# Product-key expert layer: the second expert table streamed whole and multiplied densely, in three passes over token thirds, instead of gathered

## The chip, the cores and the metric

The kernel runs on one core of a Trainium2 chip. The metric is the time of the core in microseconds (us) for one launch, as the median of the runs; lower is better. TensorE is called PE, VectorE DVE, ScalarE ACT, GpSimd POOL and SyncE SP, as in the profile.

## The reference, cut to what matters

One layer of a decoder for 1024 prompt tokens and 32 sample tokens (T = 1056), all in float32. Attention and a short convolution come first; then the expert layer, which the change is about:

```python
D_MODEL = 1024; PEER_HEADS = 8; N_KEYS = 128; N_EXPERTS = 128 * 128; PEER_TOPK = 16
def block(xblk):                                   # 256 tokens
    q = (xblk @ wq).reshape(PEER_BLOCK, PEER_HEADS, 2, D_HALF)
    sc = jnp.einsum('thpc,hpnc->thpn', q, keys)    # two sets of 128 keys
    s_top, i_top = lax.top_k(sc, PEER_TOPK)
    cand = s_top[:, :, 0, :, None] + s_top[:, :, 1, None, :]
    cand_idx = i_top[:, :, 0, :, None] * N_KEYS + i_top[:, :, 1, None, :]
    best, pos = lax.top_k(cand, PEER_TOPK)         # both reshaped to 256 per head
    experts = jnp.take_along_axis(cand_idx, pos, axis=-1)
    gates = jax.nn.softmax(best, axis=-1)
    act = gelu(jnp.einsum('thkd,td->thk', u_tab[experts], xblk))
    return jnp.einsum('thk,thkd->td', gates * act, v_tab[experts])
```

Each token picks 16 experts in each of 8 heads, 128 in all. An expert is one row of 1024 in `peer_u` (its dot product with the token goes through the gelu) and one row in `peer_v` (which is added up with the weight). Both tables have 16384 rows, 67.1 MB each. Afterwards the result is gated, added to the residual and normalised.

## The kernel before

**Units.** The tokens are cut into 33 groups of 32. A unit is one group and four of the eight heads, so that the 128 partitions hold 4 heads x 32 tokens; there are 66 units (`UNITS`), eight to a tile of 128 tokens. In unit `n`, POOL gathers for each of the 16 chosen experts a row per partition out of `peer_u` (`gather_u`, L518; 128 rows of 4 KB in one indirect DMA) into a ring of 8 buffers, and DVE forms the dot products with the token (`dots`, L1558, in eight pairs), which PE has spread over the partitions (`replicate`, L767, once for each group). Between the pairs of dots DVE picks the experts of the next unit (`top`, L1495 to L1552, six parts). ACT does the gelu (L1163) and the exp of the softmax (L1126), DVE makes the weights (`weight`, L1569, at the end of the unit), ACT scales a selector by them (L1171), and in the next unit PE sums the gathered rows of `peer_v` (`gather_v`, L529; `weigh`, L855), four at a time in its four column groups. ACT takes the sum of a group (L1181), `combine` (L865) puts four groups together, and DVE and ACT finish a tile (`gated`, L1580 to L1585; `normed`, L1592; square sum and square root, L898 and L900), SP stores it and loads the next residual.

**Pieces.** Only three tiles of the prompt and the sample tokens go through attention before the first unit. The rest of the layer for the other five tiles is cut into `PIECES`, which a list, `gaps()`, puts into the four quarters of the first 20 units, by loads that are written out by hand (`LOAD`, `FIT`, `MOST`): transposes `X`, queries `Q` and scores `W` of tiles 1 and 2, input projection `I` and convolution, attention `S`, `P`, `V`, output projection `H0`, `H1`, and the transposed result `T`. Every engine walks through the same list in its own order. The queries and scores of tiles 3 and up are made unit by unit from unit 22 on (`queries`, L825; `scores`, L836), with the whole query weight resident.

**Queues.** All gathers are issued by POOL and share one queue; SP issues the scores, residuals and outputs, ACT the weights of the pieces and the stores. The order on each engine is the order of its program; waits are on semaphores. DVE's dots wait for their gather (`u_ld`), gathers of U for the dots that free the ring (`dots_done`), gathers of V for the weighing that frees theirs (`pv_done`).

Of the kernel before, what the change touches and what calls it, by code (L numbers as in the profile page):

```python
# [35 lines left out]
VB = 4  # L36
NV = TOPK // VB
VBUFS = RING // VB
# [30 lines left out]
AFTER = [("UT", 0), ("K", 0), ("K", 1), ("K", 2)]  # L69


def woven():
# [10 lines left out]
    return parts + [("T", TT - 1)]  # L83
# [12 lines left out]
LOAD = {"T": 2, "X": 2, "Q": 7, "W": 2, "VN": 1, "KN": 1, "UT": 1, "S": 2, "P": 2, "V": 2, "H0": 7, "H1": 7}  # L96
FIT, MOST = 9, (1, 3, 2, 1)


def gaps():  # L100

    out, i = [[[], [], [], []]], WB
    while i < len(PIECES):
        step = [[], [], [], []]
        for gap, most in zip(step, MOST):
            load = 0
            while i < len(PIECES) and len(gap) < most:
# [16 lines left out]

def build(nc, a, out):
    ctx = ExitStack()
    with ctx:
# [8 lines left out]
        h2T_d = nc.dram_tensor("h2T_d", (PT, 128, D), f32, kind="Internal").ap()  # L136
        sc_d = nc.dram_tensor("sc_d", (FIRST, 128, 2 * NK), f32, kind="Internal").ap()
# [3 lines left out]
        def R(off, *shape, p=128):  # L141
# [10 lines left out]
        Vr = R(8192, RING, D)  # L152
# [48 lines left out]
        vecS = [R(18688 + D * i, D, p=NSAMP) for i in range(3)]  # L201
        x1B, h2B, h2Tst = [R(49312, D), R(25088, D)], R(48288, D), [R(50336, KT, 128), R(26112, KT, 128)]

        wq = R(18688, KT, PH * 256)
        scb = [R(35488 + 256 * i, 2, NK) for i in range(2)]
        dsel = [R(36000 + 512 * i, TOPK, GT) for i in range(2)]
        h2r = R(37024, KT, 128)
        Yp, x2b, g2v, gfv = (R(38048 + D * i, D) for i in range(4))
# [4 lines left out]
        qT4 = [R(45216 + 2048 * i, 2 * PH, 128) for i in range(2)]  # L213
        g2s = R(49312, D, p=NSAMP)
        fjunk = [R(43168, D), R(44192, D), R(50336, D)]

        h2TS = sb("h2TS", [128, KT, NSAMP])
        ident, sel = sb("ident", [128, 128]), sb("sel", [128, NSAMP])
# [6 lines left out]
        cwn = sb("cwn", [3 * CT, 128])  # L225
        cT = sb("cT", [128, KT, 9])
# [14 lines left out]
        ef = sb("ef", [128, 2, TOPK])  # L241
# [16 lines left out]
            idx_ready exp_done dots_done gelu_done w_ready diag_ready pv_done y_ev y_sum fin_rd fin_ss  # L258
            y_out pe_cmb rep_done h2r_ev out_st g1_ld pe_qn qn_ev pe_sn sn_ev""".split()
# [6 lines left out]
        h2T_st = [sem(f"h2T_st{i}") for i in range(2)]  # L266
# [39 lines left out]

        def take(sem_of, count):
            return sem_of[count % 3], 16 * (count // 3 + 1)


        @block.sync
        def _(sp):
# [95 lines left out]
            for m in (7, 8):  # L408
                load_scores(m)
# [1268 lines left out]
```

## Time and profile before

| | |
|---|---|
| median of 3 runs | 3462.53 us |
| lowest and highest run | 3441.45 and 3462.71 us |
| span of the profiled execution | 3224.8 us |
| busy: PE, DVE, ACT, POOL | 1839.0, 2027.8, 707.4, 2054.1 us |
| bytes moved by DMA | 1228.50 MB, mean 381 GB/s |

The span reaches from the first to the last instruction of one profiled execution; the time of a run has more around it. A busy time is the union of an engine's instructions; PE's are pipelined, their ends modelled, so that a matmul's length is more than its distance from the next. In the slices of the page, each digit is a tenth of busy share in a fortieth of the span. "idle before" a group is time that its engine stood, put down to the one that released it.

### The profile page before, as it was taken

The numbers are of one execution on the slowest core, as the hardware profiler recorded it, in microseconds if no ns is written. First come the engines' busy times: TensorE is split into PE (matmuls) and PEld (weight loads), VectorE is DVE, ScalarE is ACT, GpSimd is POOL, SyncE is SP. The second block draws the span as 40 slices with busy tenths as digits, with TensorE's granted clock in tenths as the row PEclk, the third lists the DMA queues.
The fourth block names the chain that finished last, engine by engine and source line by source line (L and its number), as shares of the span: only waits on it lengthen the run. The fifth ranks groups of instructions, "written<-read, shape, count | busy, mean of one in ns | idle before, by whom it ended". The sixth has DMA issues, their size and how long they took to land.

```text
span 3224.8 us, 31532 instructions
## 1 busy us (share of the span) xinstructions
PE 1839.0 (57%) x9976; PEld 857.3 (27%) x9976; DVE 2027.8 (63%) x5131; ACT 707.4 (22%) x1970; POOL 2054.1 (64%) x2211
## 2 busy tenths in 40 slices
PE   6987756776646776464444444444444444545533
PEld 2455543333322322242111122111122111222200
DVE  2336746666668777567666766666666766676663
ACT  2122122112213322022222222112222222222111
POOL 1233647666756656577777777777777677777774
PEclk8999888888867787686767666666766776666656
DMA  9827999999999999999999999999999999999997
GB/s 346 261 76 276 367 374 399 410 409 411 410 344 374 381 375 408 406 409 410 409 406 403 407 405 404 408 404 409 403 404 408 404 405 406 405 407 403 403 409 279
DMA packets 393188, 1228.50 MB, mean 381 GB/s; under 512 B 54563, under 2 KB 104719, under 8 KB 389678
## 3 DMA queue, kind: packets, MB, share of 16 engines
q0 software_dynamic: 305728, 1109.92, 86.9%
q1 hardware_dynamic: 46314, 75.12, 6.7%
q10 hardware_dynamic: 40980, 41.44, 3.9%
q8 instruction: 79, 1.29, 0.2%
q14 instruction: 87, 0.71, 0.1%
HBM read 1211.31 MB, written 16.04 MB: 381 GB/s over the span
## 4 chain that ended last, share of the span: by engine, by line
POOL 30%; DMA 29%; DVE 14%; issue 13%; PE 11%; DVEq 2%; ACTq 1%; ACT 1%; SPq 0%; POOLq 0%
DMA arena<-in_peer_u,eid 22%; POOL arena L518 15%; POOL arena L529 15%; DVE arena L1558 8%; DMA arena<-in_peer_v,eid 5%; PE PS L725 3%; PE PS L855 2%; DMA arena<-in_w_ada 1%; DVE arena L1547 1%; PE PS L697 1%; PE PS L668 1%; ACTq L959 1%; DVE arena L1542 1%; DVE ef L1550 1%; PE PS L685 1%
## 5 line engine op out<-in xcount | busy, mean ns | idle before, releaser
L1558 DVE CUSTOM_DVE_ANT_0 arena<-arena,PS 128x1024 f32<-128x1024 f32 x1056 | 1244.9, 1217 | 795.2 <-DMA arena<-in_peer_u,eid 774.3
L855 PE MATMUL PS<-arena 128*32 128x512 f32 x4224 | 825.9, 921 | 1079.0 <-DMA arena<-in_peer_v,eid 1054.6
L518 POOL DMA_INDIRECT arena<-in_peer_u,eid x1056 | 995.8, 943 | 486.6 <-issue 296.4
L529 POOL DMA_INDIRECT arena<-in_peer_v,eid x1040 | 979.9, 942 | 485.1 <-issue 288.3
L855 PEld LDWEIGHTS PS<-arena 128*32 128x32 f32 x4224 | 165.2, 145 | 1556.2 <-issue 1544.3
L1171 ACT ACTIVATE arena<-sel,wgt 128x32 f32<-128x32 f32 x1056 | 231.0, 307 | 34.9 <-DVE wgt L1569 34.4
L685 PE MATMUL PS<-arena 128*128 128x256 f32 (+1 forms) x576 | 179.4, 468 | 12.7 <-DVE arena L1401 12.7
L825 PEld LDWEIGHTS PS<-arena 128*128 128x128 f32 x1280 | 154.9, 202 | 49.1 <-issue 49.1
L825 PE MATMUL PS<-arena 128*128 128x128 f32 x1280 | 162.6, 288 | 0.0
L1159 ACT ACTIVATE arena<-PS 128x256 f32<-128x256 f32 x42 | 16.1, 383 | 666.9 <-PE PS L836 666.9
L1154 ACT ACTIVATE arena<-PS 128x256 f32<-128x256 f32 (+1 forms) x48 | 17.1, 357 | 655.4 <-PE PS L825 655.4
L685 PEld LDWEIGHTS PS<-arena 128*128 128x128 f32 x576 | 115.1, 206 | 103.2 <-issue 47.5
L725 PE MATMUL PS<-arena 128*128 128x416 f32 x288 | 116.5, 552 | 6.4 <-DMA arena<-in_w_in 4.1
L767 PE MATMUL PS<-ident,arena 128*128 128x128 f32 x264 | 52.2, 363 | 84.6 <-DVE act L1558 84.5
L697 PE MATMUL PS<-arena 128*128 128x512 f32 (+1 forms) x192 | 89.9, 623 | 10.0 <-ACT arena L1054 10.0
L1558 DVE DVE_READ_ACCUMULATOR2_ANT act<- 128x1 f32 x1056 | 87.3, 83 | 0.0
L1163 ACT ACT_TABLE_LOAD x66 | 84.7, 1283 | 1.1
L1126 ACT ACT_TABLE_LOAD x62 | 79.5, 1283 | 2.7 <-ACT arena L1054 1.2
L865 PE MATMUL PS<-arena,sel 128*32 128x512 f32 x132 | 74.8, 695 | 1.2 <-ACT arena L1181 1.2
L725 PEld LDWEIGHTS PS<-arena 128*128 128x128 f32 x288 | 55.8, 203 | 58.9 <-issue 53.2
L767 PEld LDWEIGHTS PS<-ident,arena 128*128 128x128 f32 x264 | 41.9, 188 | 97.3 <-issue 97.3
L1569 DVE SCALAR_TENSOR_TENSOR wgt<-gex,grec,gel 128x16 f32<-128x16 f32 x66 | 15.6, 237 | 73.1 <-ACT gel L1163 72.5
(241 smaller groups left out, 1954.1 us busy)
## 6 DMA issues: line engine op xcount, KB each, us to landing
arena<-in_w_ada SPq DMA_DIRECT2D x24, 1024.0 KB, 11.4
arena<-in_peer_u,eid POOLq DMA_INDIRECT x1056, 11.0
arena<-in_peer_v,eid POOLq DMA_INDIRECT x1056, 7.5
arena<-in_peer_wq ACTq DMA_DIRECT2D x10, 1024.0 KB, 11.3
arena<-in_peer_wq SPq DMA_DIRECT2D x4, 2048.0 KB, 41.1
arena<-in_w_in SPq DMA_DIRECT2D x14, 512.0 KB, 9.3
arena<-in_w_in ACTq DMA_DIRECT2D x14, 512.0 KB, 15.6
arena<-in_x_prompt ACTq DMA_DIRECT2D x8, 512.0 KB, 7.9
```

Of the source, the lines that this page charges most:

```text
L518: po.indirect_dma_start(out=Ur[:, k % RING, :], out_offset=None, in_=a["peer_u"], in_offset=bass.IndirectOffsetOnAxis(ap=eid[m % 4][:, k:k ...
L529: po.indirect_dma_start(out=Vr[:, k % RING, :], out_offset=None, in_=a["peer_v"], in_offset=bass.IndirectOffsetOnAxis(ap=eid[m % 4][:, k:k ...
L685: last = mm(PS[:, 6 + half, 0:hi - lo], winB[pos % 3][:, k, :], hTB[:, k, lo:hi], start=k == 0, stop=k == KT - 1)
L697: last = mm(PS[0:r, 6 + half, :], zq[n][:, k, :], wout[:, k, half * 512:(half + 1) * 512], start=k == 0, stop=k == KT - 1)
L725: last = mm(PS[:, pos % 4, 0:NA], win[pos % 4][:, k, :], hT[:, k, :], start=k == 0, stop=k == KT - 1)
L767: last = pe.transpose(PS[:, 4 + k // 4, (k % 4) * 128:(k % 4 + 1) * 128], h2r[:, k, :], ident[:, :])
L825: last = mm(PS[:, 6, half * r:(half + 1) * r], wq[:, k, c * 128:(c + 1) * 128], rhs[:, k, :], start=k == 0, stop=k == KT - 1)
L855: last = mm(PS[j * GT:(j + 1) * GT, half, :], dsel[m % 2][:, k, :], rows[:, k % RING, half * 512:(half + 1) * 512], start=m % 2 == 0 and q ...
L1126: act_(gex[:, par, :], best[:, par, :], ACT.Exp, bias=nbest[:, par, :], accum_out=gsum[:, par:par + 1]).then_inc(s["exp_done"], 1)
L1163: act_(gel[:, m % 2, :], act[:, m % 2, :], ACT.Gelu).then_inc(s["gelu_done"], 1)
L1171: last = act_(dsel[par][:, k, :], sel[:, :], ACT.Copy, scale=wgt[:, par, k:k + 1])
L1558: last = ve.tensor_tensor_reduce(out=Ur[:, k % RING, :], in0=Ur[:, k % RING, :], in1=hP, scale=1.0, scalar=0.0, op0=ALU.mult, op1=ALU.add, ...
```

## The change

The gathers of `peer_v` go. Instead the weights of a group are spread out into a dense table, stored to DRAM, and the whole of `peer_v` is multiplied by it.

- **Spreading.** An expert is a pair of keys (i, j). DVE transposes pair and weights of two units (`turn`), so that the partitions hold 8 heads x 16 choices and the columns the 32 tokens. For four tokens at a time (a batch, eight to a group, four to a unit) DVE compares the first key with the numbers 0 to 127 (`compare`), ACT scales that by the weight, forms the one-hot of the second key by a square and a relu (`one_hot`), and PE multiplies the two (`spread`: contraction over 128 choices, 128 x 128 results for a token). ACT takes the result from PSUM (`take_spread`) and stores 2.1 MB for each group to `W_d`. Batch `batch(n, q)` of step n and quarter q lies three steps behind the unit.
- **The dense part.** A chunk is one tile of 128 tokens and `GI` = 8 values of the first key, that is 1024 experts: `chunk` does 8 x 2 matmuls of 512 columns with spread weights (0.52 MB from `W_d`, `load_spread`) as the stationary side and rows of `peer_v` (8 x 0.52 MB, `load_rows`, shared by the three tiles of a set) as the moving side. The sum over the 16 chunks of a tile is kept in SBUF (`Yacc`) and put back by two identity matmuls. The three `SETS` of three tiles each stream all of `peer_v`: 144 chunks.
- **Order.** `chunk_places` gives chunks to the first three quarters of steps 28 to 42, 52 to 66 and 71 to 85, the last chunk of each tile to the third quarter of steps 44 to 46, 68 to 70 and 87 to 89. A step is a unit as long as there are units (66); after that steps hold only chunks and the last batches. The loop has 91 steps.
- **The rest.** All pieces get denser (`FIT`, `MOST`): those up to `T` fill steps 0 to 14. The queries and scores of tiles 3 and up become pieces too (`G`, 16 of them in steps 16 to 19, for all five tiles and the samples at once; `E`, scores stored to `sc_d`, steps 20 and 21). `h2T` stays in SBUF. `weight` of a unit moves behind the fourth pair of dots of the next one.

The diff, cut to its core:

```diff
-VB = 4
...
-VBUFS = RING // VB
+NQ = 4
+QB = GT // NQ // 2
+NBATCH = 2 * NQ
+GI = 8
+NIG = NK // GI
+SETS = ((0, 1, 2), (3, 4, 5), (6, 7, 8))
+START = (28, 52, 70)
+WBUFS = 3
...
-FIT, MOST = 9, (1, 3, 2, 1)
+LOAD = {"T": 2, "X": 2, "Q": 7, "W": 2, "VN": 1, "KN": 1, "UT": 1, "S": 2, "P": 2, "V": 2, "H0": 7, "H1": 7, "G": 9, "E": 6}
+FIT, MOST = 13, (2, 3, 3, 1)
...
+CHUNKS = [(st, ig, t) for st in range(len(SETS)) for ig in range(NIG) for t in SETS[st]]
...
+        if c == 0 or CHUNKS[c - 1][0] != st:
+            n, q = max(n + 1, START[st]), 0
+        if c in FINAL:
+            n, q = n + 1, 2
+        at.append((n, q))
+        if c not in FINAL:
+            n, q = (n + 1, 0) if q == 2 else (n, q + 1)
...
+def batch(n, q):
+    return NQ * n + q - 3 * NQ
...
+        sc_d = nc.dram_tensor("sc_d", (UNITS, 128, 2 * NK), f32, kind="Internal").ap()
+        W_d = nc.dram_tensor("W_d", (GROUPS, 128, NK * GT), f32, kind="Internal").ap()
...
+            def load_spread(c):
+                _, ig, t = CHUNKS[c]
+                g0, g1 = 4 * t, min(4 * t + 4, GROUPS)
+                for p in range(2):
+                    sp.wait_ge(w_st[p], 16 * ((g1 - 1 - (g1 - 1 - p) % 2) // 2 + 1))
+                sp.dma_start(Wc[c % WBUFS][:, 0:g1 - g0, :],
+                             W_d[g0:g1, :, ig * GI * GT:(ig + 1) * GI * GT].rearrange("g p c -> p g c")).then_inc(wc_ld[c % WBUFS], 16)
+            def load_rows(v):
+                for b in range(GI):
+                    e = (v % NIG * GI + b) * NK
+                    sp.dma_start(vslot(v, b), a["peer_v"][e:e + NK, :]).then_inc(vg_ld[v % 2], 16)
...
+                for c in [CHUNK_AT[n, q] for q in range(NQ) if (n, q) in CHUNK_AT]:
+                    st, ig, t = CHUNKS[c]
+                    if c:
+                        sp.wait_ge(s["pe_den"], c)
+                    if ig == 0 and t == SETS[st][0]:
+                        if st == 0:
+                            sp.wait_ge(s["piece_ev"], EV[len(PIECES)])
+                            load_rows(0)
+                        load_spread(c)
+                        load_spread(c + 1)
+                    if c + 2 < len(CHUNKS) and CHUNKS[c + 2][0] == st:
+                        load_spread(c + 2)
+                    if t == SETS[st][0] and st * NIG + ig + 1 < len(SETS) * NIG:
+                        load_rows(st * NIG + ig + 1)
...
-            for n in range(UNITS - 1):
...
-                        gather_v(n - 1, q)
...
+            for n in range(UNITS):
+                for b in range(NU):
+                    gather_u(n, b)
...
+                if kind == "G":
...
+                    for k in range(KT):
+                        lhs = wqA[(2 * PH - 3 + h) % 3][:, k, half * 128:(half + 1) * 128]
+                        mm(PS[:, 6, :], lhs, zfour[:, :, k, :], start=k == 0, stop=k == KT - 1)
+                        mm(PS[:, 7, 0:128], lhs, zq[PT - 1][:, k, :], start=k == 0, stop=k == KT - 1)
+                    for k in range(KT):
+                        last = mm(PS[:, 7, 128:128 + NSAMP], wqA[(2 * PH - 3 + h) % 3][:, k, half * 128:(half + 1) * 128], h2TS[:, k, :],
+                                  start=k == 0, stop=k == KT - 1)
...
+            def spread(k):
+                i = k % NBATCH
+                pe.wait_ge(s["oh_done"], k + 1)
+                if k >= 2:
+                    pe.wait_ge(s["w_ev"], k - 1)
+                for j in range(QB):
+                    last = mm(PS[:, 2 + k % 2, j * NK:(j + 1) * NK], ohA[k % 2][:, j, :], ohB[k % 2][:, j, :], start=True, stop=True)
+                last.then_inc(s["pe_spr"], 1)
+            def chunk(c):
+                st, ig, t = CHUNKS[c]
+                v, r, bank = st * NIG + ig, rows_of(t), 6 * (c % 2)
+                spread_w = Wc[c % WBUFS].rearrange("p g (t i) -> p (g t) i", i=GI)
+                if c == 1:
+                    pe.wait_ge(s["piece_ev"], EV[len(PIECES)])
+                if c - 2 in FINAL:
+                    pe.wait_ge(s["fin_rd"], FINAL[c - 2] + 1)
+                elif c >= 2:
+                    pe.wait_ge(s["y_ev"], LEFT[c - 1])
+                if ig:
+                    pe.wait_ge(s["y_ev"], LEFT[c - len(SETS[st]) + 1])
                     for half in range(2):
...
+                        mm(PS[0:r, bank + half, :], ident[0:r, 0:r], Yacc[place_of(t)][0:r, half * 512:(half + 1) * 512], start=True, stop=False)
+                pe.wait_ge(wc_ld[c % WBUFS], 16 * (c // WBUFS + 1))
+                if t == SETS[st][0]:
+                    pe.wait_ge(vg_ld[v % 2], 16 * GI * (v // 2 + 1))
+                for b in range(GI):
+                    for half in range(2):
+                        last = mm(PS[0:r, bank + half, :], spread_w[:, 0:r, b], vslot(v, b)[:, half * 512:(half + 1) * 512],
+                                  start=ig == 0 and b == 0, stop=b == GI - 1)
+                last.then_inc(s["pe_den"], 1)
...
+                    if 0 <= batch(n, q) - 1 < GROUPS * NBATCH:
+                        spread(batch(n, q) - 1)
                     for i in gap(n, q)[1:]:
                         piece(i)
...
+                    if (n, q) in CHUNK_AT:
+                        chunk(CHUNK_AT[n, q])
...
+            def one_hot(k):
+                g, i, par = k // NBATCH, k % NBATCH, k % 2
+                ac.wait_ge(s["turned"], g + 1)
+                if k >= 2:
+                    ac.wait_ge(s["pe_spr"], k - 1)
+                for j in range(QB):
+                    act_(ohA[par][:, j, :], row128[:, :], ACT.Square, scale=-1.0, bias=efT[g % 2][1][:, i * QB + j:i * QB + j + 1])
+                ac.wait_ge(s["a_done"], k + 1)
+                for j in range(QB):
+                    act_(ohB[par][:, j, :], ohB[par][:, j, :], ACT.Copy, scale=wT[g % 2][:, i * QB + j:i * QB + j + 1])
+                ac.drain()
+                act_(ohA[par], ohA[par], ACT.Relu, scale=-1.0, bias=one[:, :]).then_inc(s["oh_done"], 1)
+            def take_spread(k):
+                g, i = k // NBATCH, k % NBATCH
+                if i == 0 and g >= 2:
+                    ac.wait_ge(w_st[g % 2], 16 * (g // 2))
+                ac.wait_ge(s["pe_spr"], k + 1)
+                act_(Wst[g % 2].rearrange("p e (t i) -> p t e i", i=GI)[:, i * QB:(i + 1) * QB, :, :],
+                     PS[:, 2 + k % 2, :].rearrange("p (t e i) -> p t e i", t=QB, i=GI), ACT.Copy).then_inc(s["w_ev"], 1)
+                if i == NBATCH - 1:
+                    ac.wait_ge(s["w_ev"], k + 1)
+                    ac.dma_start(W_d[g, :, :].rearrange("p (e c) -> p e c", e=NIG), Wst[g % 2]).then_inc(w_st[g % 2], 16)
+            def take_chunk(c):
+                st, ig, t = CHUNKS[c]
+                r, bank, i = rows_of(t), 6 * (c % 2), place_of(t)
+                ac.wait_ge(s["pe_den"], c + 1)
+                if ig == 0 and st:
+                    ac.wait_ge(out_st[i], 16 * st)
                 for half in range(2):
...
+                    last = act_(Yacc[i][0:r, half * 512:(half + 1) * 512], PS[0:r, bank + half, :], ACT.Copy)
...
+            def turn(g):
+                if g >= 2:
+                    ve.wait_ge(s["oh_done"], NBATCH * (g - 1))
+                ve.drain()
+                for p in range(2):
+                    ve.transpose(efT[g % 2][p][:, :], ef[g % 2][:, p, :, :].rearrange("p u k -> p (u k)"))
+                ve.transpose(wT[g % 2][:, :], wgt.rearrange("p u k -> p (u k)")).then_inc(s["turned"], 1)
+            def compare(k):
+                g, i = k // NBATCH, k % NBATCH
+                if k == 0:
+                    ve.wait_ge(s["rowed"], 1)
+                if k >= 2:
+                    ve.wait_ge(s["pe_spr"], k - 1)
+                ve.tensor_tensor(ohB[k % 2], row128[:, :].unsqueeze(1).to_broadcast([128, QB, NK]),
+                                 efT[g % 2][0][:, i * QB:(i + 1) * QB].unsqueeze(2).to_broadcast([128, QB, NK]), ALU.is_equal).then_inc(s["a_done"], 1)
...
+                        if n and b == 3:
+                            weight(n - 1)
+                            if n % 2 == 0:
+                                turn(n // 2 - 1)
+                        if b % 2 and 0 <= batch(n, b // 2) < GROUPS * NBATCH:
+                            compare(batch(n, b // 2))
...
+                    k = batch(n, q)
+                    if 0 <= k < GROUPS * NBATCH:
+                        one_hot(k)
+                    if 0 <= k - 2 < GROUPS * NBATCH:
+                        take_spread(k - 2)
+                    c = CHUNK_AT.get((n, q), 0) - 1
+                    if c >= 0 and c not in FINAL:
+                        take_chunk(c)
                 if n + 1 < UNITS:
```

## Rows read from the trace of the kernel before

**Rows 1.** The page: busy shares of the span, then rows of the 40 slices.

```profile
PE 1839.0 (57%) x9976; PEld 857.3 (27%) x9976; DVE 2027.8 (63%) x5131; ACT 707.4 (22%) x1970; POOL 2054.1 (64%) x2211
...
DMA  9827999999999999999999999999999999999997
GB/s 346 261 76 276 367 374 399 410 409 411 410 344 374 381 375 408 406 409 410 409 406 403 407 405 404 408 404 409 403 404 408 404 405 406 405 407 403 403 409 279
```

**Rows 2.** Windows: PE, PEld, DVE, ACT, POOL busy us (instructions), clock, DMA share, GB/s.

```profile
0.00:266.00 266.00, 224.13 (x1073) 123.44 (x1074) 82.49 (x187) 58.84 (x149) 62.83 (x99) 0.94 0.68 227
266.00:1011.00 745.00, 499.64 (x2737) 272.00 (x2736) 493.07 (x1254) 168.32 (x462) 463.38 (x490) 0.82 0.99 382
1011.00:1414.00 403.00, 252.67 (x1160) 111.42 (x1160) 280.03 (x678) 103.20 (x285) 249.22 (x263) 0.79 1.00 393
...
1700.00:2600.00 900.00, 426.55 (x2532) 175.89 (x2524) 597.09 (x1543) 191.14 (x539) 644.66 (x687) 0.67 1.02 405
...
3131.00:3225.00 94.00, 37.70 (x168) 7.74 (x168) 33.88 (x63) 18.02 (x50) 45.61 (x48) 0.59 0.76 296
```

**Rows 3.** Windows of the dot products' line alone: DVE busy us (instructions).

```profile
266.00:1011.00 745.00, 295.68 (x500) 0.82 0.99 382
1011.00:1414.00 403.00, 153.71 (x260) 0.79 1.00 393
...
1700.00:2600.00 900.00, 406.80 (x688) 0.67 1.02 405
```

**Rows 4.** Waits of DVE, 1700 to 2600 us: total us, times, longest.

```profile
DVE arena L1558 <- DMA arena<-in_peer_u,eid: 260.6, 99, 5.9
DVE wgt L1569 <- ACT gel L1163: 12.4, 19, 0.9
DVE rin L1232 <- ACT ss L900: 5.6, 3, 2.0
```

**Rows 5.** Groups by line and shape, whole span: busy us, mean ns, idle before.

```profile
L529 POOL DMA_INDIRECT arena<-in_peer_v,eid x1040 | 979.9, 942 | 485.1 <-issue 288.3 <-PE PS L855 188.3 <-DVE act L1558 7.0
L855 PE MATMUL PS<-arena 128*32 128x512 f32 x4224 | 825.9, 921 | 1079.0 <-DMA arena<-in_peer_v,eid 1054.6 <-issue 14.5 <-ACT arena L1171 9.7
...
L1592 DVE SCALAR_TENSOR_TENSOR arena<-arena,rinv 128x1024 f32<-128x1024 f32 x8 | 10.3, 1290 | 0.6
```

**Rows 6.** Timeline of DVE, plain unit: start us, length us.

```profile
2417.42 0.76 DVE L1542 TENSOR_TENSOR arena<-iota,posf 128x256 f32<-128x256 f32 x2
```

**Rows 7.** Timeline of PE, two stretches: start us, length us.

```profile
1339.72 1.94 PE L767 MATMUL PS<-ident,arena 128*128 128x128 f32 x8 [5.70 <-DVE act L1558]
...
1093.51 6.71 PE L697 MATMUL PS<-arena 128*128 128x512 f32 x15
```

**Rows 8.** Groups of ACT by line and shape, whole span.

```profile
L1171 ACT ACTIVATE arena<-sel,wgt 128x32 f32<-128x32 f32 x1056 | 231.0, 307 | 34.9 <-DVE wgt L1569 34.4 <-ACT arena L1036 0.5
...
L1181 ACT ACTIVATE arena<-PS 128x512 f32<-128x512 f32 x66 | 35.7, 593 | 85.0 <-PE PS L855 85.0
```

**Rows 9.** The output projection's line: ns shortest, median, longest.

```profile
L697 PEld LDWEIGHTS PS<-arena x192: 110/190/338, 1093.5 to 1245.8; 128*128 128x128 f32 x160, 128*32 128x32 f32 x32
L697 PE MATMUL PS<-arena x192: 592/592/1222, 1093.5 to 1246.2; 128*128 128x512 f32 x160, 128*32 128x512 f32 x32
```

**Rows 10.** The page's DMA queues: packets, MB, share of 16 engines.

```profile
q0 software_dynamic: 305728, 1109.92, 86.9%
...
q10 hardware_dynamic: 40980, 41.44, 3.9%
```

**Rows 11.** Waits of DVE, 266 to 1414 us.

```profile
DVE wgt L1569 <- ACT gel L1163: 41.3, 21, 26.2
DVE PS L1351 <- PE PS L697: 19.5, 2, 14.9
DVE arena L1558 <- PE PS L767: 10.0, 4, 5.7
```

**Rows 12.** Timeline of PE at the end.

```profile
3210.99 3.62 PE L865 MATMUL PS<-arena,sel 128*32 128x512 f32 x4 [1.19 <-ACT arena L1181]
```

More of the change, by code:

```diff
@@ L82, in woven @@
             parts.append(("T", t - 1))
-    return parts + [("T", TT - 1)]
+    parts.append(("T", TT - 1))
+    parts += [("G", c) for c in range(2 * PH)] + [("E", n) for n in range((REST + 3) // 4)]
+    return parts
 WOVEN = woven()
@@ L151, in build @@
         Ur = R(0, RING, D)
-        Vr = R(8192, RING, D)
+        Wst = [R(8192 + 4096 * i, NIG, GT * GI) for i in range(2)]
         hT = R(0, KT, NA)
@@ L265, in build @@
         x1_st = [sem(f"x1_st{i}") for i in range(2)]
-        h2T_st = [sem(f"h2T_st{i}") for i in range(2)]
-        h2T_ld = [sem(f"h2T_ld{i}") for i in range(2)]
         wqA_ld = [sem(f"wqA_ld{i}") for i in range(3)]
@@ L308, in take, with stored, place_of @@
             return sem_of[count % 3], 16 * (count // 3 + 1)
+        def stored(m):
+            return (m - 8) // 4 if m < FIRST else NQ + (m - FIRST) // 4
+        def place_of(t):
+            return t - SETS[[t in tiles for tiles in SETS].index(True)][0]
         @block.sync
@@ L443, in _ @@
+            for f in range(TT - 3, TT):
+                sp.wait_ge(out_st[place_of(f)], 16 * len(SETS))
             sp.wait_ge(s["g1_ld"], 16 * NG1)
@@ L811, in _ @@
             pe.wait_ge(s["qA_ev"], PH)
-            def queries(t, h):
-                i, r = (t - AHEAD) * PH + h, rows_of(t)
-                if i:
-                    pe.wait_ge(s["qn_ev"], i)
-                if t == AHEAD:
-                    pe.wait_ge(wq_ld[h // 2], 16)
-                if h == 0 and t < PT:
-                    pe.wait_ge(h2T_ld[t % 2], 16 * (t // 2))
-                rhs = h2T[t % 2] if t < PT else h2TS
-                for half in range(2):
-                    c = 2 * h + half
-                    for k in range(KT):
-                        last = mm(PS[:, 6, half * r:(half + 1) * r], wq[:, k, c * 128:(c + 1) * 128], rhs[:, k, :], start=k == 0, stop=k == KT - 1)
-                last.then_inc(s["pe_qn"], 1)
@@ L859, in combine @@
-            def combine(g):
-                pe.wait_ge(s["y_ev"], g + 1)
-                if g % 4 == 0 and g:
-                    pe.wait_ge(s["fin_rd"], g // 4)
-                p = g % 4 * GT
-                for half in range(2):
-                    last = mm(PS[p:p + GT, 2 + half, :], sel[:, :], Yp[:, half * 512:(half + 1) * 512], start=True, stop=True)
-                last.then_inc(s["pe_cmb"], 1)
+            def spread(k):
[6 more added lines that the diff above has]
+                last.then_inc(s["pe_spr"], 1)
@@ L1182, in take_y @@
                 last.then_inc(s["y_ev"], 1)
-            for n in range(UNITS + 2):
-                t, h = (n + 9) // 8, (n + 9) % 8
+            for n in range(STEPS):
                 if n == 0:
@@ L1619, in _ @@
                         first_residual(2)
-                    weight(n)
-                elif f is not None:
+                if n == UNITS:
+                    weight(n - 1)
+                    turn(n // 2 - 1)
+                for q in range(NQ):
+                    if n >= UNITS and batch(n, q) < GROUPS * NBATCH:
+                        compare(batch(n, q))
+                if n >= UNITS and f is not None:
                     gated(f)
```

372 lines of the change are left out of this document (136 added, 236 removed).

## The prediction

> **What bounds the kernel now.** I read the page's busy shares and slices first. No engine passes 64%, but the DMA row stands at 9 in nearly every slice and the rate at 400 to 410 GB/s [rows 1]. Then I cut the span into stretches: start (266 us), prompt-side work woven into the first units, plain units, end [rows 2]. Between 1700 and 2600 us the line of the dot products ran 344 times (688 rows, every second the accumulator read) [rows 3]; at 16 in a unit that is 21.5 units, 41.9 us each. A unit gathers 16 rows per partition of U and 16 of V; each gather is 128 x 4 KB = 0.524 MB, so a unit moves 16.8 MB, and 16.8 MB at 405 GB/s is 41.4 us. The plain unit is thus bound by bytes. The waits say the same: DVE stood 260.6 us of those 900 for gathers of U, 12.1 us a unit, and 12.4 us for the gelu, 0.6 a unit [rows 4]. Three tiles are finished in the stretch, each with three passes of 1.2 to 1.3 us [rows 5], a wait of 1.9 and some small steps, 0.9 us a unit. Take these three away, and DVE needs 28.3 us for a unit. The woven part is slower, (745 + 403) us for 23.75 units, 48.3 each [rows 2, 3].
>
> **What goes, and the new limit of a unit.** All gathers of V: 1056 x 0.524 = 554 MB, half of POOL's work (979.9 us) and the weighing matmuls (825.9 us busy) [rows 5], with ACT's selector copies. A plain unit still gathers 8.39 MB of U and gets a write of the spread weights (2.10 MB a group, two units to a group) and 0.13 MB of scores: 9.6 MB, 23.7 us. That lies under DVE's 28.3 us: DVE becomes the bound. DVE gets:
> - four `compare`s of 128x512 a unit. The nearest row is the same operation on 128x256, two in 0.76 us [rows 6], so 512 columns cost 0.6 to 0.76; I take 0.65, 2.6 us a unit.
> - three small transposes and a drain every two units. No row shows a DVE transpose; below, zero; above, half of that 0.76 each, 0.6 us a unit. I take 0.4.
> - the wait for `replicate` at every second unit. Its eight transposes took 1.94 us [rows 7] and were hidden by late gathers: 1.2 us a unit now.
>
> Sum 28.3 + 4.2 = 32.5 us for a plain unit, against 41.9. The weights (`weight`) go behind the fourth pair of dots of the next unit, where the gelu is long done; that wait stays at nothing while ACT keeps up. ACT gets four batches a unit of eight 128x128, one 128x512 and one 128x512 out of PSUM: with 0.22 us for a 32-wide copy (1056 in 231.0 us) and 0.59 for a 512-wide one [rows 8], 0.3 x 8 + 1.2 = 3.6 us, 14.5 us a unit; with chunks 3.6 and the gelu and exp with their table loads about 22 of 32 us. Not the bound, but in the chain compare, one-hot, spread, next compare but one.
>
> **The dense chunks.** 144 chunks of 16 matmuls of 512 columns, and two identity matmuls more in the 135 that add to an earlier sum. Fifteen such matmuls took 6.71 us at full clock, the last one 0.59 long: (6.71 - 0.59) / 14 = 0.437, less what the first waits; 0.43 us each [rows 7, 9]. A chunk is 18 x 0.43 = 7.7 us (6.9 where it starts a sum). At the lower clock, whose rows show 1222 ns for 592, twice that. The weight loads (190 ns, [rows 9]) hide behind the 430 ns of the matmul before. But `spread_w[:, 0:r, b]` takes every eighth element, and no load in this trace has such a step. I bound it by 190 ns (nothing) and by the 430 ns that it can grow to unseen, and take nothing.
> Here the Trainium skill speaks against the change: Advanced Engine Details and Errata, section Memory Cachelines, says that SBUF works in 16-byte lines and that accesses which each fall in another line are penalised. Every weight here falls in another line. It gives no figure; by it the load grows, by the rows it stays at 190 ns, and only past 430 ns would the two sums differ.
>
> **A unit with chunks** (steps 28 to 42 and 52 to 65, 29 of them) does three chunks. Bytes: U 8.39, V rows 8 x 0.524 = 4.19, spread weights read 3 x 0.524 = 1.57, written 1.05, scores 0.13: 15.3 MB, 37.9 us at 405. PE has 23 + about 4 us, DVE 32.5, so DMA bounds. The spread weights are read in rows of 1 KB; the ACT queue, full of rows of 0.25 to 1 KB, moved 41.44 MB in 3.9% of the span, 329 GB/s, against 396 for the gathers' queue [rows 10]: up to 1.5 us more. I take 39 us, bounds 37.9 and 46 (the latter below). So the stream gives back most of what the gathers' going saves.
>
> **After the last unit.** The third set of tiles (48 chunks) begins at step 71, when nothing else is left to run: 45 x 7.7 + 3 x 6.9 = 368 us in which PE alone works; its DMA needs 5.8 MB for 23 us of PE, 14 us. Before, that stretch doesn't exist: the end from 3131 on is 94 us [rows 2]. This is where the gain goes.
>
> **The sum** (profiled execution, span 3224.8):
> - start, 266, and 8 to the first dots: 274
> - steps 0 to 15: 16 x 32.5 = 520. Woven DVE work: busy 493.1 + 280.0 less 23.75 units at 27.8 (597.1 / 21.5) = 113 [rows 2, 3]. It is now done in 16 steps and no longer under late gathers, so waits count: before, DVE waited 41.3 for the gelu, 19.5 and 10.0 for PE and little else [rows 11]; with two or three pieces to a quarter and ACT's batches ahead of them I take 70 (bounds 20 and 140). Together 703
> - steps 16 to 27 (queries and scores of the later tiles, on PE and ACT; `G` 5 us apiece in 8 us quarters): 12 x 32.5 + 8 = 398
> - 29 steps with chunks: 29 x 39 = 1131, and 10 for the first V rows, 4.2 MB beside gathers: 1141
> - steps 43 to 51: 9 x 32.5 + 20 for three tiles finished: 312
> - steps 66 to 70: one trio 23, eight batches of one-hots at 4.5 with no dots between them 36, three last chunks 23, less overlap: 80
> - third set 368, first load 4: 372
> - end: after the last matmuls the kernel took 10 us [rows 12]; with three tiles close behind each other 14
>
> Total 3294, 69 us over 3224.8. Between span and runs lie 3462.5 - 3224.8 = 237.7 us, which I leave as they are: 3462.5 + 69 = 3531.5, 2.0% slower.
>
> **Rivals.**
> - *The limits hold bare (faster).* No waits in the woven part beyond 20, chunk steps at 37.9, nothing for the first load: 50 + 32 + 10 + about 20 of the small items less, span 3182; with compares and replicate cheaper (30 us) 3150, time 3390 to 3420, 1 to 2% faster. For it: the gathers' queue ran at its limit for 2000 us without a gap [rows 1]. Against: nothing in the trace has DVE, ACT and PE in lockstep four times a unit. It decides if all waits together stay under some 30 us. 0.14.
> - *Within 1%.* The same sum with half of my waits and chunk steps at 38: 3430 to 3497. 0.22.
> - *Forecast*, 3498 to 3620: 0.46.
> - *Lockstep makes the chunk steps slow.* V rows arrive in a burst of 4.2 MB and halve the gathers' rate for 21 us; PE idles in the fourth quarter and its clock falls, as it did between bursts of weighing (0.67 mean) [rows 2]; a chunk that begins at the lower clock takes up to 15 us against a quarter of 9.7, `spread` waits behind it, `compare` behind that, and DVE's dots behind that. At 46 us a step: 29 x 7 = 203 more, 3735. It decides when PE's three chunks pass 32 us. 0.13.
> - *Strided weight loads pass 430 ns.* At 760 ns (four times 190) a chunk is 16 x 0.76 + 0.9 = 13 us: 48 x 5.3 = 255 more at the end and about as much in the chunk steps: 4000. The rule above is its ground; no row supports it. 0.05.
>
> A measurement of this kernel can tell about 1% from no change. Faster by more: 0.14. Within: 0.22. Slower: 0.46 + 0.13 + 0.05 = 0.64. The range leaves out the last rival, most of the bare limits and the far half of the lockstep: 3410 to 3680; the forecast's own is 3498 to 3620.
>
> **What would show it.** Right: dots of plain units 32 to 33 us apart per unit with DVE at 85% or more busy; chunk steps 38 to 41 with DMA at 9 and over 400 GB/s; DVE silent for the last 450 us while PE runs at full clock, matmuls 0.43 apart. Wrong if: the weight loads of the dense line last much over 190 ns and matmuls stand further apart; chunk steps have DMA under 380 GB/s and DVE waiting for `pe_spr`; the first 16 steps take under 660 or over 780 us; the third set overlaps anything.

## The result

The changed kernel takes 4182.02 us (median of 3 runs, 4181.92 to 4183.17), the kernel before 3462.53 us: 1.210 times as long, 95% interval 1.206 to 1.215. Slower was the right sign; the size was not, 3531.5 us had been predicted and the range ended at 3680. The profiled execution has a span of 4181.4 us.

The page of the kernel after: busy shares, then rows of the 40 slices. It answers to [rows 1].

```profile
PE 3483.7 (83%) x12112; PEld 2344.6 (56%) x12112; DVE 2188.5 (52%) x5495; ACT 1520.1 (36%) x3705; POOL 1076.8 (26%) x1155
...
PE   7986786575895259999998434999999989999999
...
PEclk9997897687897579999998655999999989999999
DMA  9467768467768788888887778877888443233221
GB/s 358 124 226 248 242 232 277 145 258 286 261 224 298 283 341 309 308 309 323 308 309 276 282 263 318 344 296 303 303 309 307 169 162 118 103 143 110 107 104 71
```

PE alone is busy for 3483.7 us, about as long as the whole kernel before took (3462.5 us). Not all of that is at full clock: the granted clock is 0.81 in steps 0 to 15 and 0.58 in the plain steps of the windows below. Each busy stretch of this trace taken times its granted clock adds up to about 3300 us, an estimate of PE's work at full clock. By it, even an order that never let PE wait would have won some 5%; none was tried. The two stretches of nines on PE are the chunk steps of the first two sets; the last seven slices are the third set, in which DMA falls to 1 to 3 tenths. Windows of the kernel after (columns as in [rows 2]): steps 0 to 15, steps 16 to 21 (`G` and `E`), plain steps 22 to 27, chunk steps 28 to 42, steps 43 to 51, chunk steps 52 to 64, the last steps of the second set, the third set.

```profile
266.00:1025.00 759.00, 534.05 (x2533) 365.55 (x2532) 577.22 (x1420) 321.69 (x797) 245.99 (x256) 0.81 0.69 239
1025.00:1278.00 253.00, 215.24 (x1263) 146.08 (x1265) 177.63 (x459) 120.48 (x299) 91.62 (x96) 0.91 0.73 257
1278.00:1487.00 209.00, 70.47 (x626) 60.14 (x616) 177.87 (x462) 120.67 (x294) 93.42 (x96) 0.58 0.84 304
1487.00:2245.00 758.00, 733.24 (x2091) 529.43 (x2092) 445.20 (x1150) 315.64 (x768) 229.74 (x240) 0.98 0.81 311
2245.00:2586.00 341.00, 143.05 (x490) 112.06 (x489) 279.22 (x713) 175.10 (x426) 138.12 (x144) 0.64 0.78 280
2586.00:3224.00 638.00, 631.78 (x1804) 456.70 (x1805) 385.48 (x995) 273.32 (x665) 199.09 (x208) 0.99 0.82 312
...
3224.00:3427.00 203.00, 187.46 (x531) 135.55 (x529) 47.83 (x84) 80.12 (x207) 15.63 (x16) 0.94 0.46 170
3427.00:4173.00 746.00, 745.46 (x1716) 416.03 (x1716) 11.53 (x23) 52.74 (x99) 0.00 (x0) 1.00 0.31 113
```

In the chunk steps PE is busy for 733 of 758 and 632 of 638 us at a granted clock of 0.98 and 0.99, while the DMA share is 0.81 and the rate 311 GB/s: not the stream bounds them but PE. What PE does there, in the timeline of the third set (start us, length us):

```profile
3799.74 13.90 PE L887 MATMUL PS<-arena 128*128 128x512 f32 x32
3813.48 1.88 PE L881 MATMUL PS<-arena,ident 128*128 128x512 f32 x4
3815.20 13.90 PE L887 MATMUL PS<-arena 128*128 128x512 f32 x32
3829.02 1.90 PE L881 MATMUL PS<-arena,ident 32*32 32x512 f32 x4
```

and in the groups of the whole span, by line and shape:

```profile
L887 PE MATMUL PS<-arena 128*128 128x512 f32 x4096 | 1785.8, 594 | 26.1 <-DMA arena<-W_d 20.4 <-issue 5.7
L887 PEld LDWEIGHTS PS<-arena 128*128 128x128 f32 x4096 | 1282.9, 313 | 522.0 <-issue 44.3 <-DMA arena<-W_d 20.7
...
L881 PE MATMUL PS<-arena,ident 128*128 128x512 f32 x480 | 232.1, 607 | 0.0
...
L887 PE MATMUL PS<-arena 128*32 128x512 f32 x512 | 223.2, 594 | 0.0
```

**Each float32 matmul call is two matmul instructions.** A chunk calls `mm` 16 times for the dense part and twice with the identity; the timeline shows 32 and 4 instructions. 144 chunks with 16 calls are 2304 calls, and L887 stands there 4096 + 512 = 4608 times. Next to each other they are 0.429 us apart (13.74 us for 32), as the rows of before had it, so that a chunk takes 15.46 us where the prediction had 7.7. The count was already in the rows on record: L855 is called 66 x 16 x 2 = 2112 times and stands with x4224 [rows 5]; L697 is called 96 times and stands with x192 [rows 9]; the fifteen instructions in 6.71 us [rows 7] were taken for fifteen calls. (A transpose stays one instruction: `replicate`, 33 times eight of them, stands in the trace of after with x264.)

By stages, from the starts of the instruction that writes a unit's indices (L1575, 66 of them, each in the step before its unit, so that a stretch begins a quarter of a step early; the 29th chunk step is put in at the mean of the 13 before it):

| stretch, us | predicted | after | half the dense matmuls |
|---|---|---|---|
| start | 274 | 265.6 | 265.8 |
| steps 0 to 15 | 703 | 759.4 | 772.4 |
| steps 16 to 27 | 398 | 461.6 | 461.8 |
| 29 chunk steps | 1141 | 1445.6 | 1103.9 |
| steps 43 to 51 | 312 | 340.8 | 331.0 |
| step 66 to the third set | 84 | 153.8 | 101.7 |
| third set | 368 | 745.5 | 416.3 |
| end | 14 | 8.9 | 9.8 |
| span | 3294 | 4181.4 | 3462.6 |

### The profile page after: what moved, and what is told of

Same layout as the page of the kernel before. It is cut to its first block, busy times and chain, and to the rows that moved or that the text cites. A ratio compares the mean times of both kernels' runs of the same rounds, so it can differ in the third digit from the quotient of the medians.

```text
span 4181.4 us, 38219 instructions
## 1 busy us (share of the span) xinstructions
PE 3483.7 (83%) x12112; PEld 2344.6 (56%) x12112; DVE 2188.5 (52%) x5495; ACT 1520.1 (36%) x3705; POOL 1076.8 (26%) x1155
## 4 chain that ended last, share of the span: by engine, by line
PE 71%; DVE 14%; DMA 4%; DVEq 3%; ACT 3%; issue 2%; another core or an unknown queue 1%; ACTq 1%; POOL 0%; SPq 0%
PE PS L887 47%; DVE arena L1581 7%; PE PS L881 6%; PE PS L864 4%; PE PS L709 3%; PE PS L720 3%; PE PS L769 2%; DMA arena<-in_peer_u,eid 2%; PE PS L741 1%; DMA arena<-in_w_ada 1%; PE PS L692 1%; ACT arena L1190 1%; PE PS L820 1%; PE PS L721 1%
## 5 line engine op out<-in xcount | busy, mean ns | idle before, releaser
L887 PE MATMUL PS<-arena 128*128 128x512 f32 (+1 forms) x4608 | 2008.9, 594 | 26.1 <-DMA arena<-W_d 20.4
L887 PEld LDWEIGHTS PS<-arena 128*128 128x128 f32 (+1 forms) x4608 | 1351.6, 294 | 675.7 <-issue 197.9
L1581 DVE CUSTOM_DVE_ANT_0 arena<-arena,PS 128x1024 f32<-128x1024 f32 x1056 | 1239.9, 1215 | 433.8 <-PE PS L811 312.7
L864 PE MATMUL PS<-arena 128*128 128x128 f32 x2112 | 354.4, 324 | 398.8 <-ACT arena L1200 391.9
L864 PEld LDWEIGHTS PS<-arena 128*128 128x128 f32 x2112 | 326.9, 232 | 468.8 <-ACT arena L1192 405.7
L1190 ACT ACTIVATE arena<-arena,wT 128x128 f32<-128x128 f32 x1056 | 335.9, 390 | 539.8 <-DVE arena L1611 516.5
L1187 ACT ACTIVATE arena<-row,efT 128x128 f32<-128x128 f32 x1056 | 335.4, 393 | 310.6 <-PE PS L864 271.0
L1611 DVE TENSOR_TENSOR arena<-row,efT 128x512 f32<-128x512 f32 x264 | 179.9, 681 | 445.4 <-PE PS L864 381.0
L881 PE MATMUL PS<-arena,ident 128*128 128x512 f32 (+1 forms) x540 | 260.6, 605 | 0.0
L1192 ACT ACTIVATE arena<-arena,one 128x512 f32<-128x512 f32 x264 | 190.6, 722 | 19.0 <-issue 1.1
L709 PEld LDWEIGHTS PS<-arena 128*128 128x128 f32 x576 | 112.1, 200 | 85.2 <-ACT arena L1064 15.5
L1200 ACT ACTIVATE arena<-PS 128x512 f32<-128x512 f32 x264 | 152.5, 578 | 12.5 <-PE PS L864 12.5
L741 PE MATMUL PS<-arena 128*128 128x512 f32 (+1 forms) x192 | 92.4, 639 | 17.3 <-ACT arena L1072 12.7
L769 PEld LDWEIGHTS PS<-arena 128*128 128x128 f32 x288 | 54.6, 199 | 58.7 <-issue 52.0
L1581 DVE DVE_READ_ACCUMULATOR2_ANT act<- 128x1 f32 x1056 | 86.9, 82 | 0.0
```

The source lines that it names most:

```text
L709: last = mm(PS[:, 6 + half, 0:hi - lo], winB[pos % 3][:, k, :], hTB[:, k, lo:hi], start=k == 0, stop=k == KT - 1)
L769: last = mm(PS[:, pos % 4, 0:NA], win[pos % 4][:, k, :], hT[:, k, :], start=k == 0, stop=k == KT - 1)
L864: last = mm(PS[:, 2 + k % 2, j * NK:(j + 1) * NK], ohA[k % 2][:, j, :], ohB[k % 2][:, j, :], start=True, stop=True)
L881: mm(PS[0:r, bank + half, :], ident[0:r, 0:r], Yacc[place_of(t)][0:r, half * 512:(half + 1) * 512], start=True, stop=False)
L887: last = mm(PS[0:r, bank + half, :], spread_w[:, 0:r, b], vslot(v, b)[:, half * 512:(half + 1) * 512], start=ig == 0 and b == 0, stop=b == ...
L1187: act_(ohA[par][:, j, :], row128[:, :], ACT.Square, scale=-1.0, bias=efT[g % 2][1][:, i * QB + j:i * QB + j + 1])
```

## The experiments

Theory A: every float32 matmul call is two instructions of 0.43 us, and PE so bounds the chunk steps and the third set. Theory B: the weight loads with a step of eight elements stretch the dense part. Theory C: the stream of V, or the handshakes of the spreading, make the chunk steps slow. A ratio is against runs of the kernel before on the same chip; its median was 3509.9 us beside half_dense, thin_dense, contig and bf16_top, 3464.6 us beside before_again, before_no_v, no_spread and bf16_all, 3465.9 us beside no_ident and no_v_stream.

### half_dense and thin_dense: less of the same matmuls

```diff
-                for b in range(GI):
+                for b in range(0, GI, 2):
```

In thin_dense it is `range(1)`; `stop` stands at the last block in both.

> Only every second of a chunk's eight row blocks is multiplied; streams, stores and waits stay. Theory A (each float32 matmul call is two matmul instructions of 0.43 us, so a chunk costs 36 x 0.43 = 15.5 us and PE bounds the chunk steps and the end): a chunk falls to 20 x 0.43 = 8.6 us. The third set falls from 763 to 48 x 8.7 = 418 us, the 29 chunk steps from 48 to 40-42 us (bytes then bound): 4182 - 345 - 29 x 7 = about 3630 us (3580 to 3680). Theory C (the stream of rows of V or the handshakes make the chunk steps slow): the third set falls as much, the steps stay at 46-48: about 3800 us.

> Only the first of the eight row blocks of a chunk is multiplied; all transfers and waits stay, PE has 8 x 0.43 = 3.4 us a chunk. Theory A: the chunk steps fall to the bytes' limit, 38-40 us, the third set to its bytes, 16 x 5.8 MB at 400 GB/s = 232 us, so 4182 - 531 - 29 x 9.5 = about 3380 us. Theory C: steps stay over 45 us, total over 3570 us.

Measured: half_dense 3465.0 us (0.988 of before, 0.984 to 0.992), thin_dense 3254.0 us (0.927, 0.923 to 0.931). Their windows over chunk steps 28 to 42:

```profile
1500.00:2077.00 577.00, 461.40 (x1385) 311.10 (x1386) 445.08 (x1149) 315.12 (x764) 229.58 (x240) 0.88 1.03 404
```

```profile
1500.00:2077.00 577.00, 276.20 (x872) 166.93 (x872) 445.69 (x1150) 317.11 (x768) 231.34 (x240) 0.71 1.03 404
```

The third set of half_dense lasts 416.3 us where A gave 418. Its chunk steps take 577.5 / 15 = 38.5 us and later 37.6, against 50.5 and 49.1 with all matmuls. This is the step of 39 us, with a DMA share of 1.03 and 404 GB/s, that was predicted for a chunk of 7.7 us; here one takes 20 x 0.43 = 8.6. Halving PE's work once more (thin_dense: 276 busy instead of 461) leaves the same 577 us: bytes bound them. So C falls, and A stands. My totals of 3630 and 3380 were too high: a chunk step loses 12 us, where I had put 7 and 9.5, and step 66 to the third set takes 102 us instead of 154 in half_dense. The dense matmuls of the third set of thin_dense run from 3022.0 to 3236.1 us, 214 us for the 232 of its bytes, with a DMA share of 1.00 there.

### contig: weights that lie side by side

```diff
-                spread_w = Wc[c % WBUFS].rearrange("p g (t i) -> p (g t) i", i=GI)
+                spread_w = Wc[c % WBUFS].rearrange("p g c -> p (g c)")
...
-                        last = mm(PS[0:r, bank + half, :], spread_w[:, 0:r, b], vslot(v, b)[:, half * 512:(half + 1) * 512],
+                        last = mm(PS[0:r, bank + half, :], spread_w[:, b * r:(b + 1) * r], vslot(v, b)[:, half * 512:(half + 1) * 512],
```

> The weights of a dense matmul are 128 neighbouring elements instead of every eighth (the sums come out in another order of columns, so the outputs differ; work and bytes are the same). Theory A: weight loads fall from 313 to about 190 ns, matmuls stay 0.43 us apart, total 4182 within 0.5%. Theory B (strided weight loads stretch the dense part): matmuls move together, hundreds of us faster.

Measured: 4193.0 us (1.195 of before, 1.190 to 1.201), no gain. The dense line's loads in the kernel after and in contig (ns shortest, median, longest):

```profile
L887 PEld LDWEIGHTS PS<-arena x4608: 135/313/342, 1517.7 to 4171.4; 128*128 128x128 f32 x176, 128*32 128x32 f32 x16
```

```profile
L887 PEld LDWEIGHTS PS<-arena x4608: 106/190/338, 1529.1 to 4181.0; 128*128 128x128 f32 x176, 128*32 128x32 f32 x16
```

Every eighth element costs a load 123 ns, 313 for 190, and the matmuls stay 0.429 us apart in both: at 313 ns the load still hides behind the matmul before it. B falls as a cause of time. Of the 10 us that contig's span is longer, 9 lie in steps 0 to 15 (768.4 for 759.4), where the two kernels are the same; all changed kernels with the spreading take 759 to 776 us there. Advanced Engine Details and Errata of the Trainium skill, section Memory Cachelines, expects a penalty for accesses that each fall in another line: the trace agrees on the load, and on the time there is none.

### no_ident and no_v_stream: a small part of PE's work, and a large part of the bytes

```diff
-                    for half in range(2):
-                        mm(PS[0:r, bank + half, :], ident[0:r, 0:r], Yacc[place_of(t)][0:r, half * 512:(half + 1) * 512], start=True, stop=False)
...
-                                  start=ig == 0 and b == 0, stop=b == GI - 1)
+                                  start=b == 0, stop=b == GI - 1)
```

> The two identity matmuls (four instructions) that put a chunk's earlier sum back are left out, so each chunk starts anew (outputs differ); all else of the kernel after stays. Theory A (PE bounds chunk steps and third set, every instruction of 512 columns costs 0.43 us there): 4 x 0.43 = 1.7 us less for each of the 135 chunks, 45 of them in the third set (77 us) and 87 in the 29 chunk steps (150 us): 4187 - 77 - 150 = about 3960 us. If something other than PE bounds the chunk steps, only the 77 us of the third set go: about 4110 us.

```diff
-                    if t == SETS[st][0] and st * NIG + ig + 1 < len(SETS) * NIG:
-                        load_rows(st * NIG + ig + 1)
+                    if c == 0:
+                        load_rows(1)
...
-                    pe.wait_ge(vg_ld[v % 2], 16 * GI * (v // 2 + 1))
+                    pe.wait_ge(vg_ld[v % 2], 16 * GI)
```

> Only the first two row sets of the second table are loaded; all 144 chunks multiply what lies there (outputs differ). Chunk steps move 11.1 MB instead of 15.3. Theory A (PE bounds): nothing changes but the wait for the very first rows, 4187 within 0.5%. Theory C (the stream costs time, by its bytes or by its burst beside the gathers): chunk steps fall from 49 to 40-45 us, 120 us and more faster.

Measured: no_ident 3969.4 us (1.145, 1.142 to 1.148) for the 3960 of A; no_v_stream 4180.3 us (1.207, 1.204 to 1.210) for A's 4187. Windows over chunk steps 28 to 42 of the two:

```profile
1487.00:2190.00 703.00, 674.02 (x1950) 503.84 (x1951) 454.00 (x1167) 320.25 (x778) 233.11 (x243) 0.97 0.88 339
```

```profile
1497.00:2245.00 748.00, 727.44 (x2075) 525.07 (x2076) 438.75 (x1138) 309.86 (x753) 223.02 (x234) 0.98 0.66 234
```

Without the stream the rate falls from 311 to 234 GB/s and the 15 steps take 756.2 us for 758.2. Without four of 36 instructions they take 694.5, 4.2 us less a step for 5.2 us less work. What PE does costs time there, what DMA does costs none.

### no_spread: is it the handshakes?

```diff
-                    if 0 <= batch(n, q) - 1 < GROUPS * NBATCH:
-                        spread(batch(n, q) - 1)
```

`compare`, `one_hot` and `take_spread` go in the same way; `load_spread` reads as many bytes out of rows of `peer_v`.

> Compares, one-hots, spreading matmuls and the stores of the spread weights are left out; the chunks load as many bytes from the table instead (outputs differ). In the kernel after steps 0 to 15 took 759 us where 703 were predicted. If the pieces alone make that, this kernel takes 759 - 16 x 2.6 = about 717 us there. If the handshakes of the spreading make it, 650 to 680. Plain steps fall from 33 to about 29.5 us; chunk steps stay bound by PE at 3 x 15.5 + 1 = 47 to 48 us; steps 66 to 70 lose about 100 us. Whole about 3930 to 4000 us.

Measured: 3959.0 us (1.142, 1.140 to 1.145), span 3955.3. Steps 0 to 15 take 727.8 us, near the 717 of the compares alone: that is 41 us less than the 768 or so of the kernels with the spreading, and the compares are 42. DVE still waits 73.1 us for `replicate` there (62.9 in the kernel after). The woven pieces make that stretch long, not the handshakes. Steps 66 to 70 were to lose about 100 us and lost 34: from step 66 to the third set it is 119 us for 153.8, of which PE's six chunks alone are 93. Chunk steps average 47.1 and 45.8 us, PE's 3 x 15.46 and little else, but they alternate: 30.4 and 63 us. `replicate` (L811) comes once in two steps and stands behind a chunk in PE's order, and DVE's dots (L1581) stand with it. The kernel after alternates too, 42.1 and 58.7 us, and there the two largest waits of DVE are its compare (L1611) for the spread (L864) and its dots for `replicate` (steps 28 to 42; total us, times, longest):

```profile
DVE arena L1611 <- PE PS L864: 123.3, 17, 10.9
DVE arena L1581 <- PE PS L811: 115.7, 7, 16.5
DVE arena L1581 <- DMA arena<-in_peer_u,eid: 31.5, 10, 4.6
```

The chain of the fourth rival (spread behind a chunk, compare behind the spread, dots behind the compare) is there to be seen, but as the effect of a PE that is full: in half_dense the same two waits are 18.9 and 35.5 us.

### before_again and before_no_v: the baseline

> The kernel before, unchanged, profiled again. The prediction took 237.7 us as a fixed amount between span and run; every run of the changed kernels has span and time 2 us apart, so it cannot be that. If the first profiled execution was simply one with faster transfers, this one has a span of 3460 to 3520 us, plain units of about 45 us instead of 41.9, and 365 to 380 GB/s where the first had 405. If the profiler itself shortens it, the span is again near 3225 and the time near 3500.

The edit of before_no_v: gathers of V are issued for the first ring only (and for the last unit), the wait for them is on a constant.

```diff
                 if m * NV + b >= VBUFS:
-                    po.wait_ge(s["pv_done"], m * NV + b + 1 - VBUFS)
+                    return
```

> The kernel before with all but the first and last gathers of V left out: PE weighs what lies in the ring (outputs differ). This measures the new limit of a unit by itself. If DVE's work bounds a unit without V, as the prediction has it, a plain unit takes 28.3 to 30 us and the whole 266 + 835 + 41.5 x 29.5 + 80 = about 2400 us (2350 to 2500). If the gathers of U alone were the bound, at the rate of 405 GB/s a unit takes 21 us and DVE still 28.3: the same. If waits between DVE, ACT and POOL come up instead, 32 us and more, 2550 us.

Measured: before_again 3460.1 us (0.999, 0.997 to 1.001), with a span of 3456.1. So the 237.7 us of the prediction were no fixed amount around a span: the first profiled execution was 231 us shorter than this one. A unit takes 46.1 us in it where the first had 41.9. Its window from 1700 to 2600 us [rows 2] and POOL's waits there:

```profile
1700.00:2600.00 900.00, 421.37 (x2307) 165.35 (x2311) 540.01 (x1403) 174.08 (x497) 587.85 (x624) 0.66 0.97 369
```

```profile
POOL arena L529 <- remote: 115.9, 36, 3.5
POOL arena L518 <- issue: 94.3, 309, 0.3
POOL arena L529 <- issue: 83.0, 272, 0.3
```

369 GB/s instead of 405, and 36 pauses of about 3.2 us on POOL, almost two to a unit, that the profile puts down to nothing on this core ("remote") and that the first execution did not have. What they are stays open. In the first execution POOL started a gather every 1.24 us, as a rule, which is 39.7 us for the 32 of a unit, close under the 41.4 of the bytes. So a second limit stood right beside the one that the prediction names, and no run here parts the two. The changed kernels, with half the gathers, showed 404 GB/s in their steps bound by DMA, and their span is within 2 us of the run.

before_no_v took 2540.9 us (0.733, 0.732 to 0.735), above the 2350 to 2500 expected and near the 2550 that stood for waits between the engines: a plain unit is 30.5 us, close to the 29.5 (28.3 + 1.2 for `replicate`) of the prediction, and the first 24 units, with the woven pieces, are 938 us instead of 835. The limit of DVE holds within 1 us; the waits are in the woven part, whose cost was put too low.

### bf16_top and bf16_all: one instruction to a call

bf16_top reads the upper half of every word of both operands of the dense matmul; bf16_all has one-hots, spread weights and their table in bfloat16, rounded, and cuts off only V. Both give a result of lower precision than the float32 kernel, the accumulation stays float32.

```diff
-                        last = mm(PS[0:r, bank + half, :], spread_w[:, 0:r, b], vslot(v, b)[:, half * 512:(half + 1) * 512],
+                        last = mm(PS[0:r, bank + half, :], spread_w[:, 0:r, b, 1],
+                                  vslot(v, b).bitcast(bf16).rearrange("p (c w) -> p c w", w=2)[:, half * 512:(half + 1) * 512, 1],
```

> The dense matmuls read only the upper 16 bits of each word of weights and rows (both operands then bfloat16, cut off, not rounded: a coarser result), same bytes and waits. Theory A: a bfloat16 matmul is one instruction where a float32 one is two, 16 of them to a chunk, and about 0.22 us long if it takes a column per clock; with the 4 identity instructions 5.2 us a chunk instead of 15.5. Third set 48 x 5.2 = 250 us, chunk steps 38-40 us: about 3390 us. If only the number of passes falls and each stays 0.43 us: 8.6 us a chunk, as half_dense, about 3630 us.

> As bf16_top, but one-hots, spread weights and their copy in DRAM are bfloat16 from the start (rounded), V's words still cut off. The spreading matmuls are 4 to a batch instead of 8, a group's store and a chunk's read of weights are half as long: 14.0 MB a chunk step instead of 15.3, 34.6 us at 405 GB/s. Expected: chunk steps 35 to 36 us instead of 38, first steps a little shorter, so 3301 - 29 x 2.5 = about 3220 us (3180 to 3260). If DVE and its waits bound the steps and not bytes, they stay at 37-38: 3290 us.

Measured: bf16_top 3301.5 us (0.942, 0.937 to 0.946), bf16_all 3248.0 us (0.937, 0.935 to 0.939). bf16_all in the third set (timeline of PE), and its groups of the spreading line and the dense one:

```profile
3102.80 1.88 PE L882 MATMUL PS<-arena,ident 128*128 128x512 f32 x4
3104.51 3.83 PE L888 MATMUL PS<-arena 128*128 128x512 bf16 x16
3108.27 1.90 PE L882 MATMUL PS<-arena,ident 32*32 32x512 f32 x4
```

```profile
L888 PE MATMUL PS<-arena 128*128 128x512 bf16 x2048 | 543.4, 421 | 83.5 <-DMA arena<-W_d 67.8 <-issue 15.4 <-ACT arena L1216 0.3
...
L865 PE MATMUL PS<-arena 128*128 128x128 bf16 x1056 | 127.4, 258 | 733.2 <-ACT arena L1202 678.9 <-issue 28.1 <-ACT arena L1194 26.1
```

The same 16 calls are now 16 instructions, 0.229 us apart: 3.7 us instead of 13.7. The spreading line has 1056 instructions for 2112. A float32 call of 512 columns costs 2 x 0.429 = 0.858 us, a bfloat16 one 0.229, 3.7 times less. bf16_top's chunk steps take 38.4 and 37.5 us and its third set 263, near A's 38 to 40 and 250; its 3390 for the whole was too high for the reasons given for thin_dense. Chunk steps of bf16_all, with 14.0 MB instead of 15.3, take 35.8 us and later 37.2, for 34.6 by the bytes; in the later ones DVE waits 75.6 us in 13 steps for gathers of U, at 377 GB/s. With cheap chunks the changed schedule beats the kernel before by 6.3%, at the lower precision.

## Why the prediction was wrong

**The step that failed is the first line of "The dense chunks".** "A chunk is 18 x 0.43 = 7.7 us": the 0.43 was right (0.429), the 18 was the number of calls; there are 36 instructions. The counts x4224 and x192 stood in the rows [rows 5, 9] and were not held against the number of calls. From it come:

- the third set, 745.5 us for 368 (+377);
- the chunk steps, 49.8 us on average for 39: PE's "23 + about 4" is 46.4 + 4, above the 37.9 of the bytes, and PE bounds them (+305);
- `G`, "5 us apiece in 8 us quarters": it also is two instructions to a call, 10.6 us apiece in PE's timeline, and four of them are 42 us in a step of 32.5; part of +64 for steps 16 to 27;
- step 66 to the third set (+70), whose chunks and spreads stand in PE's order one behind another.

Against the span, the sum was 887 us too low (3294 for 4181.4). Against the runs it looks like 650, since 237.7 us had been added that don't exist for the changed kernel. That step was wrong as well, in the other direction.

**The sign was luck.** The changed kernel's span lies 2 us under its run, so the forecast of the sum for it is 3294 us, 4.9% less than the 3462.5 of the runs before: faster. Only the 237.7 us made "slower" of it. What did make it slower, PE at twice the price, is in no term.

**What held.** A plain step with spreading: 31.4 to 33.8 us in steps 23 to 27 for 32.5. One compare: 0.681 us for 0.65. Chunk steps bound by bytes at 404 GB/s: 38.5 and 37.6 us for 39, shown with a chunk of 8.6 us. The strided loads do not matter for the time, though they grow to 313 ns. DVE silent and PE at full clock to the end: yes, for 750 us and not 450. With half of the matmuls the whole sum is 3462.6 - 3294 = 169 us off, 48 of it for the chunk of 8.6 instead of 7.7 in the third set.

**Smaller terms.** Steps 0 to 15, 759.4 for 703: DVE's waits add up to about 150 us, not 70; 62.9 of them are for `replicate` behind pieces on PE, which is busy 534 of 759 us there and stands in no term of that stretch. Finishing three tiles costs 11 us a step (43.0, 42.3 and 43.1 against 32), 33 and not 20; 21.3 of it is the wait for the square root:

```profile
DVE rin L1255 <- ACT ss L916: 21.3, 3, 7.3
```

**The rivals.** Bare limits and "within 1%" rested on the same chunk. The lockstep rival named the point from which it decides, PE's three chunks past 32 us; they are 46.4, and the steps came out at 49.8 where it gave 46. But its cause, a clock that falls between bursts, did not come: the granted clock was 0.98 and 0.99. Its condition should have been checked against the instruction counts. A second way to see it: 135 chunks of 36 and 9 of 32 instructions at 0.429 us are 2209 us; the kernel before has 1839 us of PE, 826 of it weighing [rows 1, 5]; 1839 - 826 + 2209 and 354 for the spreads, as measured after, is 3576 us of PE, more than the whole time before. The 1839 and the 354 hold stretches at the lower clock, so that this is a warning and not a bound; it would have been enough to look again.

The Trainium skill has a rule that bears on it. FP8 and Floating Point Precision, section TensorE Precision Notes, says that a true float32 product goes through the array four times. The runs here show 0.858 us against 0.229 for the same 512 columns, 3.7 times. The kernel before has no bfloat16 matmul to hold the 0.43 us against, so that the rule could only have raised the question; the counts in the rows answer it.

## What to carry to other kernels

Before a count of calls is multiplied by a duration, hold the `x` of a group against the number of calls in the source: an instruction of the profile may be half a call. Then add up each engine's busy time for the new work before anything is scheduled; if one engine's total comes near the old span, there is little left that an order could win. And a profiled span that is 7% off the runs may be another kind of execution, not a span with a fixed rest: compare a new kernel with the same kind of number.

## What the runs showed of the hardware

- A float32 matmul call of 512 columns is two instructions of 0.429 us at full clock (a float32 transpose is one instruction); the bfloat16 call is one of 0.229 us, even with an operand read at a step of two.
- A load of 128 x 128 float32 weights with a step of eight elements takes 313 ns for 190, and is hidden behind the 429 ns from one matmul to the next.
- The same program of gathers ran its units in 41.9 us in one execution and in 46.1 in another, with pauses of 3.2 us on POOL in the second and a rate of 369 instead of 405 GB/s.
- A compare of 128x512 on DVE took 681 ns with a float32 result and 679 with a bfloat16 one.
